# Four activation tiles of a split-float transformer kernel placed 16, 48, 8 and 24 bytes past a multiple of 64

**Profile.** The page is one execution under the profiler, slowest core; times in us unless marked ns, Lnnn a source line. Parts: engine busy times, 40 slices in busy tenths (PEclk is TensorE's granted clock), DMA queues, the critical chain, the costliest instruction groups (busy, mean ns, idle before and its releaser), DMA issues.

```text
span 1203.7 us, 26180 instructions
## 1 busy us (share of the span) xinstructions
PE 1180.3 (98%) x9666; PEld 1155.8 (96%) x9666; DVE 875.4 (73%) x1383; ACT 644.8 (54%) x1055; POOL 295.9 (25%) x285
## 2 busy tenths in 40 slices
PE   7999999999999999999999999999999999999997
PEld 6998999999997999999999999999999999999997
DVE  7776766656696766756667578888767678888853
ACT  4666555544446555543445456666544455665533
POOL 4001400012230500023400263344321025444421
PEclk9999999999999999999989999999999999999999
DMA  9643555555652655464544345554556555555461
GB/s 295 193 140 97 184 181 182 195 175 174 158 167 71 184 193 183 163 202 161 172 142 142 106 140 176 177 190 161 170 191 210 194 176 176 175 188 186 134 201 58
DMA packets 212097, 203.52 MB, mean 169 GB/s; under 512 B 11824, under 2 KB 211760, under 8 KB 212032
## 3 DMA queue, kind: packets, MB, share of 16 engines
q1 hardware_dynamic: 211888, 202.44, 52.6%
q10 hardware_dynamic: 144, 0.20, 0.1%
HBM read 201.57 MB, written 1.05 MB: 168 GB/s over the span
## 4 chain that ended last, share of the span: by engine, by line
PE 94%; DVE 3%; issue 1%; ACT 1%; POOL 1%; DMA 0%; DVEq 0%; POOLq 0%; ACTq 0%
PE gemm L719 28%; PE gemm L721 28%; PE gemm L720 28%; PE gemm L730 2%; PE gemm L731 1%; PE gemm L732 1%; DVE w_lo L1599 1%; PE score L910 1%; DVE act_a L1608 1%; PE score L1025 1%; PE misc L755 0%; DMA w_raw<-in_fox_w_in 0%; PE score L1028 0%; PE score L1128 0%; PE gemm L927 0%
## 5 line engine op out<-in xcount | busy, mean ns | idle before, releaser
L1599 DVE TENSOR_TENSOR w_lo<-w_raw,w_hi 128x1024 fp32r<-128x1024 f32 (+2 forms) x404 | 483.5, 1201 | 158.5 <-ACT w_hi L1238 157.1
L719 PE MATMUL gemm<-act_a,w_hi 128*128 128x256 f32 x1704 | 489.0, 287 | 9.3 <-DVE act_a L1608 8.8
L1238 ACT CAST w_hi<-w_raw 128x1024 fp32r<-128x1024 f32 (+2 forms) x404 | 401.3, 998 | 173.7 <-PE gemm L721 168.2
L720 PE MATMUL gemm<-act_a,w_hi 128*128 128x256 f32 x1704 | 484.6, 284 | 0.0
L721 PE MATMUL gemm<-act_a,w_lo 128*128 128x256 f32 x1704 | 484.4, 284 | 0.0
L719 PEld LDWEIGHTS gemm<-act_a,w_hi 128*128 128x128 f32 x1704 | 329.3, 193 | 14.0 <-DVE w_lo L1599 9.4
L720 PEld LDWEIGHTS gemm<-act_a,w_hi 128*128 128x128 f32 x1704 | 329.7, 193 | 0.1
L721 PEld LDWEIGHTS gemm<-act_a,w_lo 128*128 128x128 f32 x1704 | 329.5, 193 | 0.0
L719 PE MATMUL gemm<-hid,w_hi 128*128 128x256 f32 x864 | 242.1, 280 | 0.0
L720 PE MATMUL gemm<-hid,w_hi 128*128 128x256 f32 x864 | 241.7, 280 | 0.0
L721 PE MATMUL gemm<-hid,w_lo 128*128 128x256 f32 x864 | 241.7, 280 | 0.0
(11 more groups left out here) (268 smaller groups left out, 1406.7 us busy)
## 6 DMA issues: line engine op xcount, KB each, us to landing
w_raw<-in_ffn_w_up SPq DMA_DIRECT2D x76, 1024.0 KB, 5.2
w_raw<-in_ffn_w_down SPq DMA_DIRECT2D x32, 1024.0 KB, 4.9
w_raw<-in_gla_w_in SPq DMA_DIRECT2D x12, 1024.0 KB, 5.3
w_raw<-in_ffn_w_down SPq DMA_DIRECT2D x16, 768.0 KB, 4.1
w_raw<-in_sc_w_in SPq DMA_DIRECT2D x12, 1024.0 KB, 5.1
w_raw<-in_fox_w_in SPq DMA_DIRECT2D x11, 1024.0 KB, 5.8
w_raw<-in_ffn_w_down SPq DMA_DIRECT2D x16, 640.0 KB, 3.8
w_raw<-in_fox_w_out SPq DMA_DIRECT2D x4, 1024.0 KB, 4.9
```

The lines of the kernel that those rows point to most:

```text
L719: nc.tensor.matmul(ps, wh[:, k, cols], act[:, k0 + k, 0, :], start=start and k == 0, stop=False)
L720: nc.tensor.matmul(ps, wh[:, k, cols], act[:, k0 + k, 1, :], start=False, stop=False)
L1238: nc.scalar.copy(split_half(w_hi, nc_, nj), raw_half(nc_, nj)).then_inc(w_hi_ready, 1)
L1599: nc.vector.tensor_tensor(split_half(w_lo, nc_, nj), raw_half(nc_, nj), split_half(w_hi, nc_, nj).bitcast(F32), ALU.subtract).then_inc(w_l ...
```

**Starting point.**

- time, median of 3 executions: 1201.06 us (1200.96 to 1206.78)
- span of the profiled execution: 1203.7 us
- TensorE matmul, busy: 1180.3 us (98% of the span), 9666 instructions
- TensorE weight load, busy: 1155.8 us (96%), overlaps the matmuls
- VectorE, busy: 875.4 us (73%)
- ScalarE, busy: 644.8 us (54%)
- GpSimd, busy: 295.9 us (25%)
- DMA, mean: 169 GB/s
- mean granted TensorE clock: 0.994 of full speed

**Reference program.**

```python
def first_block(x, ...):
    for layer in range(DEPTH):                      # 2
        h = rms_norm(x, norm_mix_g[layer])
        x = x + (fox_mixer(h, ...) if layer < N_A_LAYERS else mla_mixer(h, ...))
        x = x + sq_relu_mlp(rms_norm(x, norm_ffn_g[layer]), ffn_w_up[layer], ffn_w_down[layer])
        ...                                         # shared keys and values after layer 0
    return rms_norm(x, final_norm_g)

def second_block(x, ...):
    for i in range(DEPTH):                          # 2
        h = rmsnorm(x, norm_mix_g[i])
        x = x + (gla_mixer(h, ...) if i % N_MIXERS == 0 else short_conv_mixer(h, ...))
        x = x + conv_ffn(rmsnorm(x, norm_ffn_g[i]), ffn_w_up[i], ffn_conv_w[i], ffn_w_down[i])
    return rmsnorm(x, final_norm_g)
```

**Modification.** A helper, `split_tiles`, allocates a flat tile that is 32 words (128 bytes) longer than needed and hands out a view that starts a given number of words in. `act_a` starts 4 words (16 bytes) in, `act_b` 12 words (48 bytes). For `hid` and `m_act`, which begin at an address that is not a multiple of 64, the start is first moved up to the next multiple of 64 bytes and then 2 words (8 bytes) and 6 words (24 bytes) further. All that is allocated behind them moves up by the 128 bytes of each longer tile. The weight slots keep their addresses, multiples of 128. No instruction is added, removed or reordered.

```diff
+LINE = 32
...
+        def split_tiles(name, n, words):
+            flat = sb(name, [P, 2 * T * n + LINE], F32R)
+            return flat[:, words:words + 2 * T * n].rearrange("p (n s t) -> p n s t", s=2, t=T)
+
...
-        act_a = sb("act_a", [P, KD, 2, T], F32R)
-        act_b = sb("act_b", [P, KD, 2, T], F32R)
+        act_a = split_tiles("act_a", KD, 4)
+        act_b = split_tiles("act_b", KD, 12)
...
-        hid = sb("hid", [P, DFF // P, 2, T], F32R)
+        hid = split_tiles("hid", DFF // P, (-arena // 4) % 16 + 2)
...
-        m_act = sb("m_act", [P, 5, 2, T], F32R)
+        m_act = split_tiles("m_act", 5, (-used[0] // 4) % 16 + 6)
```

**After the run.** The kernel needs nearly the same time, 0.24% less.

| | before | after |
|---|---|---|
| median time, 18 executions each | 1204.31 us (1200.96 to 1206.78) | 1200.92 us (1195.14 to 1204.88) |
| ratio, 95% interval | | 0.9976 [0.9964, 0.9987] |
| span of the profiled execution | 1203.7 us | 1197.3 us (time of that execution 1199.25 us) |

The account below looks back on a forecast made before the run. TensorE was taken to bound the kernel, its matmul pitch setting the end. From 1201 us, 16 us saved on the `act` tiles and no change for `hid` gave 1185 us, range 1150 to 1212.

Parts of the forecast that it names:

- The bound: Whole kernel: TensorE bounds it with 94% of the chain that ended last, so matmul pitch sets the end.
- VectorE's and ScalarE's writes to the moved tiles: Writes to the re-placed tiles: a few per cent of those engines' work and hardly on the chain; no time priced.
- the pitch depends on the place relative to the weights: Split-float product: pitch follows where the moving tile lies relative to the weights, 2.5 ns between the two cases shown.
- The two pitches: Steady TensorE stages: 116.8 ns per matmul where `hid` moves, 119.3 ns where `act_a` does, from counts per stretch.
- the `act` tiles come to `hid`'s present pitch: Some 6,340 matmuls with `act_a` or `act_b`, token blocks included: 2.5 ns less each, 16 us saved, all on the path.
- `hid` was put down with no change: The 2,590 matmuls with `hid` moving, now on 8 bytes: taken to keep their pitch, no change in time.
- strongest case for a slower kernel: Starts at no multiple of 32 bytes worse: `hid` loses 6.5 us, `act` tiles 16 us, 1224 us; slower had 0.20.

**Why the prediction had the direction and missed the size.**

The forecast was 16 us saved, 1201 to 1185 us; measured are 3.4 us, 1204.31 to 1200.92 us, within 0.5%, which had been given a chance of 0.16.

The main cause of the measured outcome: TensorE's pitch, the time from the start of one matmul to the start of the next, depends on how many bytes the moving tile starts behind the stationary weights, modulo 256. The change took `act_a` from distance 0 to 16 (119.9 to 118.0 ns, the mean over its stages) and `act_b` from 0 to 176 (119.9 to 119.2), which saves 10.4 us, and `hid` from 160 to 200 (117.3 to 120.0), which costs 6.9 us. That the distance from the weights counts is shown by moving only the weights by 64 bytes modulo 256, with no activation tile's start changed modulo 256: `act_a` went from 120.0 to 113.4 ns in its longest stages and the kernel took 1176.39 us, against 1205.44 us for the kernel before on the same chip.

The table gives the distance modulo 256, by the allocator's sums, and the mean pitch in the stages. "At 32" and "at 192" name kernels with all four tiles 32 bytes past a multiple of 64, and 192 bytes past the weights modulo 256. In token blocks the weights are the moving tile and an activation tile is the stationary one:

| distance | pitch, ns | where |
|---|---|---|
| 0 | 120.0 | `act_a`, `act_b` before; `hid` with the weights moved by 32 |
| 16 | 118.7, or 116.7; short stretches 113.3 | `act_a` in the changed kernel |
| 32 | 116.7, one stage 117.8 | `act_a` with all tiles at 32 |
| 96 | 120.0 | `act_a` with the weights moved by 32, `hid` with the weights moved by 64 |
| 128 | 118.7 | `act_b` with all tiles on multiples of 64 |
| 160 | 117.3, or 118.7 | `hid` before; `act_b` with all tiles at 32; token blocks with the weights moved by 32 (117.5) |
| 176 | 119.2 | `act_b` in the changed kernel |
| 192 | 113.4, or 117.8 | any of the tiles, in three runs |
| 200 | 120.0 | `hid` in the changed kernel |
| 224 | 118.3 | `hid` with `hid` alone or all tiles at 32; token blocks with all tiles at 32 |

Point by point:

- The bound was right: TensorE's matmuls hold 94% of the chain before and after, and the windows of the long stages are full. That VectorE's and ScalarE's writes to the moved tiles would not matter held too: the largest group of VectorE's writes to `act_a` took 839 ns a piece before and 838 after, ScalarE's 506 and 507. These writes are more than the few per cent of their work that were said, about 11% of VectorE's instruction times and 14% of ScalarE's, but nothing of it shows in the time: the pitch changes add up to 3.7 us, inside the interval of 1.6 to 4.3 us of the measured difference.
- That the pitch depends on the place relative to the weights was right, as the run with only the weights moved by 64 bytes shows. The two pitches, read as 116.8 and 119.3 ns, were 0.5 to 0.7 ns low, as a count takes in the matmul that reaches into the stretch: they are 117.3 and 120.0, 2.7 ns apart and not 2.5.
- The step that failed first: that the `act` tiles come to `hid`'s present pitch, at 117.3 ns, once they leave their place. It rested on two cases, a multiple of 64 bytes and 32 past one, which the prediction told apart modulo 64. The places differ modulo 256: with all tiles on multiples of 64, `act_a` kept 120.0 ns, `act_b` had 118.7 and `hid` 113.4. The term was forecast at 16 us and measured 10.9 us: `act_a` came to 118.0 ns on average, `act_b` to 119.2, the token blocks to 118.3.
- The second step that failed, and the larger miss: `hid` was put down with no change and without a reason. It went from 117.3 to 120.0 ns, 2592 x 2.67 ns = 6.9 us more, which takes back two thirds of the gain. The prediction had priced just this loss, at 6.5 us, only as a part of its strongest case for a slower kernel.
- Left out altogether: where the helper puts the tiles modulo 256. The longer `act_a` pushes `act_b` on by 128 bytes, so that it stands at 176 and not at 48. The two longer tiles push `hid` on by 256 bytes, which leaves its distance alone, but moving its start up to the next multiple of 64 adds 32 bytes and the 8 come on top: 200 in place of 160. With `hid` put back to 32 past a multiple of 64 in the changed kernel it stood at 224 and got 118.3 ns, not the 117.3 of before.
- Not foreseeable from the rows: one place can have more than one pitch. In the changed kernel `act_a` ran at 118.7 ns in most stages and at 116.7 in its last one. With all tiles at distance 192 the kernel took 1161.76 us and not the 1151 us that 113.4 ns everywhere would give. Within a stage the pitch changes only where the stream is interrupted: in the eight traces, 118 stretches of `act_a`, `act_b` and `hid` have at least 100 matmuls and no start more than 135 ns after the one before, and in none do the mean pitches of the four quarters differ by more than 0.4 ns. In the long `act_a` stages the interruptions come after about 20 matmuls. That this makes the wider spread of the changed kernel's times, 1195.14 to 1204.88 us, is not shown: one execution was traced.
- The direction was right in part by luck. None of these 118 stretches, in any run, had a pitch over 120.1 ns, so the `act` tiles, at 120.0, stood where a move could hardly cost anything, and `hid` where it could; the two pitches of the kernel before didn't show that. At distance 96 or 200, where other tiles had 120.0 ns, the `act` tiles would have saved nothing, and by `hid`'s 6.9 us the kernel would have become slower (an estimate from these pitches).

What stays open: what in the chip makes the distance count, and what in an interruption chooses between the pitches of one place. In the timelines the weights of one matmul load while the one before it streams its moving tile; that the two reads hinder each other is one reading of the run with the weights moved, but it is not shown, as no run took the weight load away.

The Trainium skill, "TensorE: Matmul & The Clock Gate", section "Back-to-back issue gap", says that in a stream of weight loads and matmuls the spacing is set by both, pipelined, and gives N/2.4 + 2.5 ns for an isolated matmul at full clock, an estimate of 109.2 ns for 256 columns. The traces agree that the weights' side counts, and each of the 118 uninterrupted stretches lay above that estimate, at 113.3 to 120.0 ns. The Trainium skill, "SBUF — State Buffer", section "SBUF: two separate sides", lists a second, independent read port for weight loads and says that TensorE never waits on anyone there. Measured here, moving only the weights by 64 bytes changed the pitch by 6.6 ns of 120; the measurement decides: the stream isn't independent of where the weights lie.

**What to carry to other kernels.**

Where TensorE never stops, count matmuls per stretch for each moving tile: two tiles with the same shape, clock and engine mix but different counts show that the layout is at work, and placing four tiles anew was worth 44 us of 1205 here. Work out the addresses of weights and moving tiles in full, not modulo the number in the change's name, and include what a longer tile pushes along. Two places give no rule for a third: price an untried place in both directions, or try several in one kernel, tile by tile, and read the pitch of each in every stage, as one place can have two.

**What was not expected of the hardware.**

Moving a 128x256 fp32r tile against 128x128 weights gave pitches from 113.3 to 120.0 ns in the stretches of at least 100 matmuls without an interruption, with nothing changed but addresses; the granted clock was 1.00 in the windows of the long stages. The distances between starts form exact cycles (116, 119, 125; or 113, 113, 114; or 120 alone) that run through hundreds of matmuls, while VectorE and ScalarE begin and end work of their own. The same tile at the same address can run on more than one cycle: 113.4 or 117.8 ns at distance 192, 118.7 or 116.7 at distance 16, and it kept its cycle until the stream was interrupted.
